# Hybrid decoder block on 8 cores: the tiles after each RMS norm transposed by DMAs in place of TensorE and ScalarE

## What was changed

The eight transposes and the copy of each norm tile are replaced by one DMA from SBUF to SBUF with transpose, issued from SyncE, 32 for the first head and 16 in the output stage. Each reads a tile of 128x1024 bf16 and writes its place in hT or h2T. The ring xn grows from four buffers to eight, the cost C_N goes from 2.2 to 1.2, the four loads of x for tiles 4 to 7 are issued from ScalarE, and later loads of x stand behind the transposes in SyncE's order. The norm tiles no longer use PSUM banks.

```diff
-C_N = 2.2
+C_N = 1.2
...
-    ar = Arena(ohgT[:].rearrange("p h t -> p (h t)").bitcast(F32)[:, 4 * D:8 * D], 4 * D)
+    ar = Arena(ohgT[:].rearrange("p h t -> p (h t)").bitcast(F32)[:, 2 * D:8 * D], 6 * D)
     xt += [ar.alloc([128, D], F32) for _ in range(4)]
+    xn += [ar.alloc([128, D], BF16) for _ in range(4)]
...
+    def hT_group(pe, k):
+
+        for ti in range(4 * k, 4 * k + 4):
+            pe.wait_ge(S[f"n_hT{ti % 8}"], 16 * (ti // 8 + 1))
+
...
-        def norm_tr(ti):
-            bank = ring("n", ti)
-            pe.wait_ge(S["n_xn"], ti + 1)
-            for kt in range(8):
-                t = pe.transpose(out=psb(bank)[:, kt * 128:(kt + 1) * 128],
-                                 in_=xn[ti % 4][:, kt * 128:(kt + 1) * 128], identity=ident[:])
-            t.then_inc(S["n_tr"], 1)
...
-                if x >= LAG:
-                    ti = x - LAG
-                    act.wait_ge(S["n_tr"], ti + 1)
-                    act.activation(out=hT[:, :, ti * 128:(ti + 1) * 128],
-                                   in_=psb(RB[("n", ti)])[:, 0:1024].rearrange("p (k t) -> p k t", k=8),
-                                   func=AF.Copy).then_inc(S["n_hT"], 1)
                 if x < 32:
                     act.wait_ge(S[f"x_in{x % 8}"], 16 * (x // 8 + 1))
+                    if x < 4:
+                        act.dma_start(out=xt[x + 4], in_=x_seq[(x + 4) * 128:(x + 5) * 128, :]).then_inc(
+                            S[f"x_in{x + 4}"], 16)
...
-        for ti in range(6, 32):
-            x_tile(ti)
-            if ti == 7:
+        for ti in range(32):
+            sp.wait_ge(S["n_xn"], ti + 1)
+            sp.dma_start(out=hT[:, :, ti * 128:(ti + 1) * 128], in_=xn[ti % 8], transpose=True).then_inc(
+                S[f"n_hT{ti % 8}"], 16)
+            if ti + 8 < 32:
+                x_tile(ti + 8)
+            if ti == 3:
                 sp.dma_start(out=Btf, in_=btab_in[0].rearrange("p a b -> p (a b)")).then_inc(S["bt_in"], 16)
...
-            if tt >= 2:
-                pe_tr_out(pe, tt - 2)
...
-            if tt >= 2:
-                copy(tt - 2)
-        copy(14)
-        copy(15)
...
             if tt >= 3:
-                dve.wait_ge(S["o_tr"], tt - 2)
+                dve.wait_ge(S[f"o_hT{(tt - 3) % 4}"], 16 * ((tt - 3) // 4 + 1))
...
+            if tt >= 3:
+                t2 = tt - 3
+                sp.wait_ge(S["o_xn"], t2 + 1)
+                sp.dma_start(out=h2T[:, :, t2 * 128:(t2 + 1) * 128], in_=xn2[t2 % 3], transpose=True).then_inc(
+                    S[f"o_hT{t2 % 4}"], 16)
...
             if ft == 0:
-                pe.wait_ge(S["o_hT"], 4 * (g + 1))
+                for b in range(4):
+                    pe.wait_ge(S[f"o_hT{b}"], 16 * (g + 1))
```

More of the change, by code:

```diff
@@ L106 @@
     "h_m1 h_nk h_ns h_o h_oh h_qe h_qg h_rl h_rs h_s1 h_s2 h_s3 h_sg h_sm h_sn h_sq h_st h_te h_v h_vt "
-    "h_z h_zl km kmf kq_ln kq_mm kq_ones kq_out kq_rs kq_sq m_ma m_mb m_mg m_mm m_th mk_out n_hT n_rstd "
-    "n_sq n_tr n_var n_xn o_hT o_mm o_rstd o_sq o_tr o_var o_x1 o_xn v_mm v_out wf_in wg2_in wi_in wk_in "
+    "h_z h_zl km kmf kq_ln kq_mm kq_ones kq_out kq_rs kq_sq m_ma m_mb m_mg m_mm m_th mk_out n_rstd "
+    "n_sq n_var n_xn o_mm o_rstd o_sq o_var o_x1 o_xn v_mm v_out wf_in wg2_in wi_in wk_in "
     "wo_in wq2_in wq_in wv_in fg_in0 fg_in1 fg_in2 fg_in3 fu_in0 fu_in1 fu_in2 fu_in3 mk_in0 mk_in1 "
-    "mk_in2 mk_in3 mk_in4 mk_in5 o_st0 o_st1 x1_st0 x1_st1 x1_st2 x1r_in0 x1r_in1 x_in0 x_in1 x_in2 x_in3 "
-    "x_in4 x_in5 x_in6 x_in7 xres_in0 xres_in1 xres_in2 "
[2 rows of a table added]
 ).split()
@@ L390, in build_program @@
         if kind == "n":
-            if x_ >= LAG:
-                users.append(("n", x_ - LAG))
-        elif kind == "u":
+            continue
+        if kind == "u":
             users.append(("u", 72 * h_ + x_))
@@ L447, in ring @@
                     pe.wait_ge(S["g_mT"], i0 + 1)
-                elif k0 == "n":
-                    pe.wait_ge(S["n_hT"], i0 + 1)
                 else:
@@ L468, in kq_job @@
                 if h == 0:
-                    pe.wait_ge(S["n_hT"], 4 * i + 4)
+                    hT_group(pe, i)
                 for kt in range(8):
@@ L565, in pe_attn @@
         for (h, kind, x), pend in zip(ITEMS, PEND):
-            if kind == "n":
-                if x >= LAG:
-                    norm_tr(x - LAG)
-            elif kind == "u":
+            if kind == "u":
                 qk(h, x)
@@ L576, in pe_attn @@
                     masks(h, MASK_TR[x])
-            else:
+            elif kind != "n":
                 if kind == "v":
@@ L606, in pe_step @@
                 if h == 0:
-                    pe.wait_ge(S["n_hT"], 4 * k + 4)
+                    hT_group(pe, k)
                 if k >= 1:
@@ L842, in norm_xn @@
             dve.wait_ge(S["n_rstd"], ti + 1)
-            if ti >= 4:
-                dve.wait_ge(S["n_tr"], ti - 3)
-            dve.scalar_tensor_tensor(out=xn[ti % 4], in0=xt[ti % 8], scalar=rstd1[:, ti:ti + 1], in1=gB,
+            if ti >= 8:
+                dve.wait_ge(S[f"n_hT{ti % 8}"], 16 * (ti // 8))
+            dve.scalar_tensor_tensor(out=xn[ti % 8], in0=xt[ti % 8], scalar=rstd1[:, ti:ti + 1], in1=gB,
                                      op0=ALU.mult, op1=ALU.mult).then_inc(S["n_xn"], 1)
@@ L1185, in x_tile @@
         def x_tile(ti):
-            if ti >= 8:
-                sp.wait_ge(S["n_xn"], ti - 7)
             sp.dma_start(out=xt[ti % 8], in_=x_seq[ti * 128:(ti + 1) * 128, :]).then_inc(S[f"x_in{ti % 8}"], 16)
@@ L1194, in sp_main @@
         sp.dma_start(out=cst, in_=cst_in).then_inc(S["c_in"], 16)
-        for ti in range(4, 6):
-            x_tile(ti)
-        for ti in range(6, 32):
-            x_tile(ti)
-            if ti == 7:
+        for ti in range(32):
[5 more added lines that the diff above has]
+            if ti == 3:
                 sp.dma_start(out=Btf, in_=btab_in[0].rearrange("p a b -> p (a b)")).then_inc(S["bt_in"], 16)
@@ L1298, in pool_merge @@
                                op=ALU.add).then_inc(S["m_mg"], 1)
-    def pe_tr_out(pe, tt):
-        pe.wait_ge(S["o_xn"], tt + 1)
-        if tt >= 2:
[L1304 to L1308, removed]
     def pe_out(pe):
@@ L1386, in sp_out @@
         sp.wait_ge(S["m_mm"], 64)
-        for tt in range(18):
+        for tt in range(19):
             b = tt % 3
@@ L1393, in sp_out @@
                 sp.dma_start(out=xres[b], in_=x_seq[r0:r0 + 128, :]).then_inc(S[f"xres_in{b}"], 16)
-            if tt >= 2:
+            if 2 <= tt < 18:
                 t1 = tt - 2
@@ L1420, in gate_up @@
             mm.then_inc(S["f_u"], 1)
[L1422 to L1426, removed]
+        for it in range(4 * NFT):
             gate_up(it)
@@ L1477, in pool_ffn @@
             if ft == 10:
-                pool.wait_ge(S["o_hT"], 16)
+                for b in range(4):
+                    pool.wait_ge(S[f"o_hT{b}"], 64)
                 for b in range(3):
@@ L1485, in sp_ffn @@
             sp.wait_ge(S[f"x1_st{b}"], 16 * (6 if b == 0 else 5))
-        sp.wait_ge(S["o_hT"], 16)
+        for b in range(4):
+            sp.wait_ge(S[f"o_hT{b}"], 64)
         for it in range(33):
```

## What the kernel has to compute

```python
def rmsnorm(x, g):
    xf = x.astype(jnp.float32)
    y = xf * lax.rsqrt(jnp.mean(xf * xf, axis=-1, keepdims=True) + NORM_EPS)
    return (y * g.astype(jnp.float32)).astype(x.dtype)

# BATCH = 4, SEQ = 4096, D_MODEL = 1024, 8 heads of 128 in both branches, D_FF = 2816
h = rmsnorm(x, attn_norm_g[l])
proj = h @ w_in[l]
hq, hf, hi, hg, aq, ak, av, gl = jnp.split(proj, IN_SPLITS, axis=-1)
y_hg = hgrn2_mix(hq, hf, hi, hg, lb_all[l], hg_out_norm_g[l]) @ w_branch_hg[l]
...
att = moba_attention(qh, kh, vh, rel_bias_table)
y_at = att.transpose(0, 2, 1, 3).reshape(B, S, AT_WIDTH) @ w_branch_attn[l]
gates = jax.nn.sigmoid(gl.reshape(B, S, N_BRANCH, D))
merged = gates[:, :, 0, :] * y_hg + gates[:, :, 1, :] * y_at
x = x + merged @ w_out[l]
h2 = rmsnorm(x, ffn_norm_g[l])
x = x + (jax.nn.silu(h2 @ w_ffn_gate[l]) * (h2 @ w_ffn_up[l])) @ w_ffn_down[l]
```

## Where the time went without the edit

| | |
|---|---|
| time, median of 3 runs | 1977.49 us (1950.65 to 2174.3) |
| profiled execution, its own time | 1936.18 us |
| its span, slowest of 8 cores | 1934.6 us (1927.4 to 1934.6) |
| granted TensorE clock, mean of a core | 0.982 to 0.987 |
| TensorE busy | 1778.7 us, 92% |
| VectorE busy | 1105.9 us, 57% |
| ScalarE busy | 1030.6 us, 53% |
| GpSimd busy | 435.2 us, 22% |
| moved by DMA | 129.66 MB, mean 67 GB/s |

### Profiler output for the unedited kernel

How to read it: one execution, slowest core, us unless ns; L and a number is a source line. 1 busy time by engine, 2 the same in 40 slices (tenths; PEclk the granted TensorE clock), 3 DMA queues, 4 the chain that set the end, 5 groups by cost and what they waited for, 6 DMA issues and landing times.

```text
span 1934.6 us, 44943 instructions; the slowest of 8 cores (1927.4 to 1934.6 us)
## 1 busy us (share of the span) xinstructions
PE 1778.7 (92%) x15069; PEld 1135.8 (59%) x15232; DVE 1105.9 (57%) x2476; ACT 1030.6 (53%) x2012; POOL 435.2 (22%) x662
## 2 busy tenths in 40 slices
PE   4678999989999989989899898999998999999999
PEld 3457767757678577577686684444444444444444
DVE  3767877778788687677787782111154333333111
ACT  5987777778778777787787782111143111111000
POOL 3432222213223213123222232333131111110000
PEclk9989999999999999999999998999999999999999
DMA  9402212113125023022122225332195775430332
GB/s 251 146 23 59 55 23 64 41 32 71 25 48 79 2 61 66 15 61 52 32 55 42 45 58 82 44 44 27 18 267 147 95 85 53 42 33 12 109 114 104
DMA packets 138685, 129.66 MB, mean 67 GB/s; under 512 B 70528, under 2 KB 111584, under 8 KB 138464
## 3 DMA queue, kind: packets, MB, share of 16 engines
q0 software_dynamic: 79472, 42.48, 17.4%
q1 hardware_dynamic: 58992, 84.30, 15.2%
HBM read 152.19 MB, written 17.02 MB: 87 GB/s over the span
## 4 chain that ended last, share of the span: by engine, by line
PE 72%; DVE 8%; issue 8%; ACT 6%; POOL 3%; DMA 2%; DVEq 0%; ACTq 0%; SPq 0%; another core or an unknown queue 0%; POOLq 0%
PE ps L1438 8%; PE ps L1419 8%; PE ps L1414 8%; PE ps L471 5%; PE ps L496 5%; PE ps L611 4%; PE ps L551 4%; PE ps L665 4%; PE ps L1241 3%; PE ps L1237 3%; PE ps L1250 3%; PE ps L1245 3%; PE ps L477 2%; PE ps L520 2%; PE ps L680 2%
## 5 line engine op out<-in xcount | busy, mean ns | idle before, releaser
L741 ACT ACTIVATE arena<-ps 128x512 bf16<-128x512 f32 (+1 forms) x560 | 307.6, 590 | 52.1 <-PE ps L524 45.6
L551 PE MATMUL ps<-arena 128*128 128x129 bf16 x2240 | 219.6, 222 | 12.3 <-DVE arena L899 9.9
L551 PEld LDWEIGHTS ps<-arena 128*128 128x128 bf16 x2240 | 168.7, 99 | 34.8 <-issue 19.9
L1448 ACT ACTIVATE arena<-ps 128x512 f32<-128x512 f32 x88 | 52.4, 597 | 247.5 <-PE ps L1414 247.5
L899 DVE TENSOR_TENSOR arena<-arena 128x1024 bf16<-128x1024 bf16 x216 | 166.1, 769 | 17.6 <-ACT arena L741 15.9
L520 PE MATMUL ps<-arena 128*128 128x256 bf16 x576 | 156.7, 274 | 20.9 <-ACT arena L741 8.9
L1414 PE MATMUL ps<-hT,arena 128*128 128x512 bf16 x692 | 166.6, 381 | 4.0 <-DVE ohgT L1459 3.3
L1109 POOL TENSOR_SCALAR arena<-arena 128x128 bf16<-128x128 f32 x256 | 110.9, 449 | 258.2 <-DVE arena L996 225.9
L1419 PE MATMUL ps<-hT,arena 128*128 128x512 bf16 x688 | 164.8, 379 | 0.8
L1114 POOL TENSOR_TENSOR arena<-arena 128x512 f32<-128x512 f32 x64 | 93.4, 1460 | 244.3 <-DVE arena L1015 238.5
L1455 DVE SCALAR_TENSOR_TENSOR arena<-arena,ps 128x512 f32<-128x512 f32 x88 | 60.5, 688 | 153.5 <-ACT arena L1448 153.5
(11 more groups left out here) (187 smaller groups left out, 3497.7 us busy)
## 6 DMA issues: line engine op xcount, KB each, us to landing
arena<-mask_d SPq DMA_DIRECT2D x216, 128.0 KB, 3.2
arena<-w_in POOLq DMA_DIRECT2D x72, 256.0 KB, 6.4
attT<-x_seq SPq DMA_DIRECT2D x16, 512.0 KB, 6.6
ohgT<-x_seq SPq DMA_DIRECT2D x16, 512.0 KB, 7.4
hT<-x_seq SPq DMA_DIRECT2D x16, 512.0 KB, 10.2
out<-hT SPq DMA_DIRECT2D x16, 512.0 KB, 8.9
hT<-out SPq DMA_DIRECT2D x32, 256.0 KB, 2.8
out<-hT SPq DMA_DIRECT2D x32, 256.0 KB, 2.0
```

Source lines behind the costliest of these rows:

```text
L551: mm = pe.matmul(O[:, qi * 130:qi * 130 + 129], P[:, c:c + 128], Vaug[:, 2 * n + r_, 0:129], start=(n == 0 and r_ == 0 and qi == 0), stop= ...
L741: act.activation(out=PT[u % 6][:, 0:w], in_=PS[RB[("u", u)]][:, 0:w], func=AF.Exp).then_inc(S["a_exp"], 1)
```

## Measured

The edit cost 0.77% of the run time.

The changed kernel takes 1962.59 us (median of 19 runs), the kernel before 1956.66 us over the 19 runs beside it; the ratio is 1.0077, with a 95% interval of 1.0058 to 1.0096, so it is slower by about 15 us. (The medians still hold runs that were disturbed, the ratios do not, and they are what is used from here on.) The profiled execution took 1959.36 us, with a span of 1957.8 us; before these were 1936.18 and 1934.6.

The account below looks back on a forecast made before the run. It took the first head to have no saturated engine and the output stage to be DMA-limited. First head -19 us and output stage about +10 us gave net -9 us, 1968 us from 1977, range 1932 to 2065 (8 in 10).

Parts of the forecast that it names:

- What bounds the two stages: First head: ScalarE (115.2 of 150 us) and TensorE (92.9) not saturated; output stage: DMA engines the limit, share 1.12.
- The cost of one DMA transpose: Both stages: one tile takes 0.7 us (4 KB pieces) to 2.9 us (256-byte pieces) of all 16 DMA engines.
- the cheap bound: Both stages: a tile moved in 4 KB pieces takes 0.7 us of all 16 DMA engines.
- The first head gives back 19 us: First head: a little over half of ScalarE's 32.5 us of copies is saved, -19 us; the norm chain stays.
- The output stage pays about 10 us: Output stage: no gain from TensorE's 9.7 us, about +10 us, partly from last tiles late before the FFN.
- The way to the other side: First head's DMA work 164 us or more, output stage up to 47 us longer, 2040 us; slower by over 2%: 0.32.

## Review

### Why the prediction was wrong

The prediction was 1968 us from 1977, that is 9 us faster; measured was 0.77% slower, about +15 us. The absolute time of 1962.59 us lies within the predicted range of 1932 to 2065 and near 1968, but that is luck: the 1977 it started from was the median of three runs, and over 19 runs the kernel before takes 1956.66. The direction was wrong.

**What bounds the two stages: right for the first head, half right for the output stage.** It said that neither ScalarE nor TensorE is saturated in the first head. With every transpose of the first head left out, and no DMA in its place, the kernel was 0.52% faster, ScalarE 24 us less busy and the attention only 12.6 us earlier. It also said that the DMA engines are the limit of the output stage while TensorE has some room there. The share of the DMA engines was 1.04 over that stage, but TensorE was busy for 63.3 of its 67.8 us and waited for 4.5: it had next to no room. After the change the loads did set the pace: VectorE waited 33.6 us for loads of x in place of 17.0, and TensorE was busy for only 59.0 of 72.5 us.

**The cost of one DMA transpose: inside its bounds, but well above the cheap one.** It bounded a tile of 256 KB at 0.7 to 2.9 us of all 16 engines and summed near the cheap bound. The trace shows about 1050 packets, nearly all of 256 bytes. A tile took 2.1 us in the mean of the first 150 us, worked out from the growth of the queues' time, or 124 GB/s, and 1.4 us, or 190 GB/s, from 130 to 150 us, where only transposes ran. The Trainium skill, page "DMA: Bandwidth & Descriptors", section "Latency and other measured facts", has 261 GB/s for a DMA transpose whose middle dimension is not contiguous. By that, a tile would be an estimated 1.0 us; here it was 1.4 us alone and 2.1 us beside loads, and the measurement decides.

**The first head gives back 19 us: this is the step that failed.** It counted what the engines save and left out what the first tiles wait for. With the DMAs in the first head alone, the kernel was 0.59% slower, +11.5 us where -19 were forecast. The size of the term was too large as well: with nothing at all in the transposes' place, on the schedule of the changed kernel, the kernel gained 10 us (3 to 18).

**The main cause of the measured outcome is the fill of the pipeline.** TensorE's first product that reads the transposed input started at 52.1 us in place of 25.6. It needs four transposed tiles, and their transposes stood in the DMA engines beside the loads of the next x tiles and the weights. The second one held SyncE for 12.4 us (10.3 to 19.5 us for the longest of the first four on each of the eight cores), where a transpose in quiet engines takes 1.2 us to issue, and the third, whose data was ready at 23.2 us, was issued at 32.2. Over the eight cores the attention of the first head then started 13.4 us later in the mean, most of the 15 us lost. Three runs show it. With only the first four of the 48 tiles put back on TensorE and ScalarE, the first product started at 27.3 us and the kernel was at 1.0006 of the time before: 14 of 15 us were back. With all transposes still by DMA but x loaded four tiles ahead from one queue in place of eight from two, the first product started at 33.3 us and the ratio was 1.0017. With both, and the output stage as before, the kernel was 0.38% faster than before. All three have the schedule of the changed kernel, so the new cost of a norm tile in the schedule is not what lost the time; whether it gave some of the 0.38% was not tried.

**Why the first transposes were so slow beside loads: measured, its mechanism open.** From 10 to 32 us a packet of SyncE's queue took 122 ns while ScalarE's queue carried loads too, and 51 ns with x loaded four tiles ahead from SyncE alone, at mean sizes of 1.3 and 0.9 KB, so a part of the difference is the mixture. The engines also moved less: 165 GB/s at a share of 1.11 from 20 to 40 us, where the kernel before moved 270 GB/s at 1.04, and while the second transpose still held SyncE their share fell to 0.44 (27 to 31 us). The Trainium skill, page "DMA: Bandwidth & Descriptors", section "Queues, rings and completion order", says that each DMA engine takes turns between its queues and empties a whole packet of one before it goes to the next. The trace does not show what one turn carried: from 20 to 32 us SyncE's queue moved 0.56 MB in 802 of the profile's packets, ScalarE's 0.70 MB in 193, about four for one and not one for one. So turn-taking is not shown to be the cause. How much of it is the second queue and how much the greater amount in flight was not tried apart.

**The output stage pays about 10 us: right in sign, too large, and by another way.** With the DMAs in the output stage alone, the kernel was 0.23% slower, +4.5 us (+1 to +8). The prediction had put part of it on the last tiles arriving late before the FFN; TensorE shows no wait for a transposed tile there. What comes late are the loads of x: SyncE issues them in between, and each transpose of this stage holds it for 2.7 us (median), up to 5.8. That slower transfers have a part in it is not excluded.

**The way to the other side** was named as small pieces in order behind the loads on one queue, with 164 us or more of DMA work as the reason and 2040 us as the price. The small pieces were right. The order on SyncE was there too, but with that order kept and only the loads of x changed most of the loss went away. The amount was not what counted: with 28 of the 32 transposes by DMA, the DMA engines were at a share of 0.83 from 50 to 130 us, and the kernel was still faster than before. It was where in time the first of them stood, and what stood in the engines beside them.

### What to carry to other kernels

Moving work from a compute engine to the DMA engines is priced twice: by what the engine saves in the steady part, and by the latency of the first units while the start of the kernel has the DMA engines busy with loads; the second can be larger than the first, as here, and it hides from every mean over a stage. Keep the first group that a pipeline waits for on engines that have little else to do then (here TensorE and ScalarE before 25 us), and let bulk prefetch follow the transfers that are on the path. What an engine is relieved of bounds the gain from above; one run with the work left out says how much of it can reach the end.

### What the runs showed of the hardware that was not expected

A DMA transpose of a tile of 128x1024 bf16 from SBUF to SBUF is about 1050 packets, nearly all of 256 bytes. With only transposes in the engines it cost 1.4 us of all 16 of them, held SyncE for 1.2 us and landed after 3.0 us. Beside other transfers it cost 2.1 us in the mean, and in the first 50 us it held SyncE for up to 12.4 us on the profiled core and 19.5 us on another (17.5 us in the run with DMAs in the first head alone); nothing behind it on SyncE was issued meanwhile.

Beside these first transposes the DMA engines moved 165 GB/s at a share of 1.11 (20 to 40 us), where with loads alone, in the kernel before, they moved 270 GB/s at 1.04. A share near 1 says that packets are under way, and not how much is moved.

TensorE's granted clock in the first head was lower when its transposes had gone away: 0.88 of full speed from 50 to 130 us in the kernel before, 0.81 with no transposes and 0.83 in the changed kernel, a mixture of its two levels, 2.4 and 1.2 GHz. It ran 469 matmuls in these 80 us before, 405 with no transposes and 330 in the changed kernel, and was busy for 53.9, 55.0 and 50.9 us. The cost is small: from 27 us to the attention the K, Q and forget-gate products (512 columns) were busy for 39.5 us over 131 recorded before, and 40.4 us over 129 with no transposes.
